# The softplus of the stick-breaking rounds as a rounded and a low part

## What was changed

The softplus is rounded by ScalarE into a tile of its own (`soft_hi`), VectorE subtracts that from the plain softplus into `soft_lo`, and the product with the triangular matrix of -1 and 0 is made twice, with the rounded and with the low part. The triangular matrix is copied once into a rounded tile, `later_keys`. The softplus has two buffers in place of three, the parts one each. The sum of earlier rounds (L722) and GpSimd's running sum stay plain. New semaphores order the copy, the subtraction and the products; their names in two lists are left out below.

```diff
@@ -369,7 +369,9 @@
     pos_i = turns
     m.clear(top=A_Y, end=A_T)
     q, k, v = m.take(2, S), m.take(2, S), m.take(2, NB, P)
-    soft, run, aw = m.take(3, 2, HALF), m.take(2, 2, HALF), m.take(2, 2, HALF)
+    soft, soft_hi = m.take(2, 2, HALF), m.at("soft_hi", m.top, F32R, 2, HALF)
+    m.top += 2 * HALF
+    run, aw = m.take(2, 2, HALF), m.take(2, 2, HALF)
     so_three = m.take(3, S)
     ao = Split(m.at("attended_hi", A_Y, F32R, DC, S), m.at("attended_lo", A_Y + DC * S, F32R, DC, S))
     m.clear(top=A_T)
@@ -382,6 +384,8 @@
         return rows_order[t // MLA_H]
 
     small = m.take(3, T)
+    soft_lo = m.at("soft_lo", m.top, F32R, 2, HALF)
+    later_keys = m.at("later_keys", A_CONST + C_LVL + -C_LVL % 8 + 2 * P, F32R, P)
     osum, first_sum, peak, gains = m.take(HALF), m.take(HALF), m.take(T, 2), m.take(DC)
     dg = m.at("diagonals", A_CONST + C_LVL + -C_LVL % 8, F32, 2, P)
     sums = (first_sum, osum)
@@ -711,10 +715,13 @@
 
             def sums_of(u):
                 i, g, kb, c0 = plan.rounds[u]
-                pe.wait_ge(sp_ready, u + 1)
-                for e in range(2):
-                    mm = pe.matmul(z_ps[u % 2][:, e, c0:HALF], m.c(C_NGEQ), soft[:, u % 3, e, c0:HALF], start=False, stop=True,
-                                   skip_group_check=True)
+                if u == 0:
+                    pe.wait_ge(keys_ready, 1)
+                pe.wait_ge(soft_low, u + 1)
+                for part in (soft_hi, soft_lo):
+                    for e in range(2):
+                        mm = pe.matmul(z_ps[u % 2][:, e, c0:HALF], later_keys, part[:, e, c0:HALF], start=False, stop=True,
+                                       skip_group_check=True)
                 if not plan.begins(u):
                     c1 = plan.rounds[u - 1][3]
                     pe.wait_ge(sum_ready, plan.sums(u - 1))
@@ -1008,11 +1015,18 @@
                     if u < U:
                         c0 = plan.rounds[u][3]
                         yield plan.time(u, 0.3)
-                        part = soft[:, u % 3, :, c0:HALF]
+                        part = soft[:, u % 2, :, c0:HALF]
                         act.wait_ge(low_done, u + 1)
                         act.activation(part, part, ACT.Exp).then_inc(exp_done, 1)
                         act.wait_ge(exp_done, u + 1)
                         act.activation(part, part, ACT.Ln, bias=1.0).then_inc(ln_done, 1)
+                        yield plan.time(u, 0.7)
+                        if u == 0:
+                            act.activation(later_keys, m.c(C_NGEQ), ACT.Copy).then_inc(keys_ready, 1)
+                        act.wait_ge(sp_ready, u + 1)
+                        if u >= 1:
+                            act.wait_ge(arg_ready, u)
+                        act.activation(soft_hi[:, :, c0:HALF], part, ACT.Copy).then_inc(soft_high, 1)
 
             def latent():
                 yield T_LOW + 1.0
@@ -1214,7 +1228,7 @@
                         continue
                     yield plan.time(u, 0.75)
                     i, g, kb, c0 = plan.rounds[u]
-                    new, old, part = run[:, u % 2], run[:, (u - 1) % 2], soft[:, u % 3]
+                    new, old, part = run[:, u % 2], run[:, (u - 1) % 2], soft[:, u % 2]
                     pool.wait_ge(sp_ready, u + 1)
                     if u >= 2:
                         pool.wait_ge(arg_ready, u)
@@ -1317,12 +1331,12 @@
             def stick():
                 for u in range(U):
                     i, g, kb, c0 = plan.rounds[u]
-                    part, z = soft[:, u % 3, :, c0:HALF], z_ps[u % 2][:, :, c0:HALF]
+                    part, z = soft[:, u % 2, :, c0:HALF], z_ps[u % 2][:, :, c0:HALF]
                     yield plan.time(u, 0.1)
                     dve.wait_ge(z_done, u + 1)
-                    if u >= 3:
-                        dve.wait_ge(arg_ready, u - 2)
-                        dve.wait_ge(sum_ready, plan.sums(u - 3))
+                    if u >= 2:
+                        dve.wait_ge(soft_low, u - 1)
+                        dve.wait_ge(sum_ready, plan.sums(u - 2))
                     dve.tensor_scalar(part, z, SB_LIM, None, ALU.min).then_inc(low_done, 1)
                     if u >= 2 and plan.ends(u - 2):
                         yield plan.time(u, 0.25)
@@ -1330,6 +1344,9 @@
                     yield plan.time(u, 0.6)
                     dve.wait_ge(ln_done, u + 1)
                     dve.tensor_tensor(part, z, part, ALU.max).then_inc(sp_ready, 1)
+                    yield plan.time(u, 0.85)
+                    dve.wait_ge(soft_high, u + 1)
+                    dve.tensor_tensor(soft_lo[:, :, c0:HALF], part, soft_hi[:, :, c0:HALF].bitcast(F32), ALU.subtract).then_inc(soft_low, 1)
                 yield plan.time(U + 1, 0.25)
                 keep(U - 1)
 
```

More of the change, by code:

```diff
@@ L470, in first_block @@
                "v_turned", "v_kept", "v_out", "kr_in", "staged_a", "staged_b", "z_done", "low_done", "exp_done", "ln_done",
-               "sp_ready", "sum_ready", "arg_ready", "a_ready", "av_done", "o_kept", "tab_in", "lat_squared", "lat_added",
+               "sp_ready", "soft_high", "soft_low", "keys_ready", "sum_ready", "arg_ready", "a_ready", "av_done", "o_kept", "tab_in", "lat_squared", "lat_added",
                "lat_summed", "lat_logged", "lat_rooted", "lat_scaled", "lat_hi", "lat_lo", "k_turned", "k_rope",
@@ L482, in first_block @@
             unit_kept, stored_a, stored_b, stored_c, v_turned, v_kept, v_out, kr_in, staged_a, staged_b, z_done, low_done,
-            exp_done, ln_done, sp_ready, sum_ready, arg_ready, a_ready, av_done, o_kept, tab_in, lat_squared, lat_added,
+            exp_done, ln_done, sp_ready, soft_high, soft_low, keys_ready, sum_ready, arg_ready, a_ready, av_done, o_kept, tab_in, lat_squared, lat_added,
             lat_summed, lat_logged, lat_rooted, lat_scaled, lat_hi, lat_lo, k_turned, k_rope, product_done, kept, q_turned,
```

## The program it belongs to

```python
def stick_breaking_block(q_blk, k_pre, v_pre, t0):
    z = jnp.einsum('bqhd,bkhd->bhqk', q_blk, k_pre).astype(jnp.float32) * SB_SCALE
    strict = s_idx[None, :] < t_idx[:, None]
    sp = jnp.where(strict, jax.nn.softplus(z), 0.0)
    excl = lax.cumsum(sp, axis=3, reverse=True) - sp
    log_a = jax.nn.log_sigmoid(z) - excl
    a = jnp.where(strict, jnp.exp(log_a), 0.0)
    return jnp.einsum('bhqk,bkhd->bqhd', a.astype(v_pre.dtype), v_pre)
```

## Where the time went without the edit

| | before |
|---|---|
| median of 3 runs | 3321.08 us (3318.97 to 3322.14) |
| the profiled execution | 3326.65 us |
| its span | 3324.9 us |
| TensorE matmul busy | 3175.3 us (96%) |
| VectorE busy | 1482.7 us (45%) |
| ScalarE busy | 1152.6 us (35%) |
| GpSimd busy | 742.8 us (22%) |
| product of the softplus, L716 | first start 119.6 us, last 544.5 us |

### Profiler output for the unedited kernel

One profiled execution on the slowest core, in us unless ns is written; L12 is line 12 of the kernel. 1 busy time (PEld: TensorE's weight loads), 2 busy tenths in 40 slices (PEclk: granted clock), 3 DMA queues, 4 the chain that ended last, 5 costly groups with the idle time before them and its releaser, 6 DMA issues. The chain is left out here.

```text
span 3324.9 us, 36569 instructions
## 1 busy us (share of the span) xinstructions
PE 3175.3 (96%) x14817; PEld 2461.7 (74%) x14817; DVE 1482.7 (45%) x1852; ACT 1152.6 (35%) x1690; POOL 742.8 (22%) x352
## 2 busy tenths in 40 slices
PE   6999999999999999998999999999999999999997
PEld 4765544677888888877667778888777678888885
DVE  4113345555222232476366766666645322333245
ACT  4234444333121211342463333333444442323233
POOL 2222111153222222243121010102111112222234
PEclk9999999999999999999999999999999999999998
DMA  3212000031111111234432121212433343132124
GB/s 117 108 45 83 32 1 16 1 129 57 45 51 50 46 51 45 69 111 147 108 121 83 39 69 50 67 58 79 137 111 106 115 152 114 58 114 102 57 92 136
DMA packets 113822, 263.50 MB, mean 79 GB/s; under 512 B 9208, under 2 KB 50424, under 8 KB 113528
## 3 DMA queue, kind: packets, MB, share of 16 engines
q1 hardware_dynamic: 104440, 228.93, 21.2%
q10 hardware_dynamic: 9216, 32.25, 2.4%
HBM read 199.80 MB, written 60.29 MB: 78 GB/s over the span
## 5 line engine op out<-in xcount | busy, mean ns | idle before, releaser
L1209 POOL TENSOR_TENSOR w_lo<-raw,w_hi 128x1024 fp32r<-128x1024 f32 x114 | 276.2, 2423 | 734.7 <-ACT w_hi L954 687.9
L1927 PE MATMUL psum<-normed_hi,w_hi 128*128 128x512 f32 x984 | 424.6, 432 | 13.2 <-PEq L184 7.6
L2429 POOL TENSOR_TENSOR w_lo<-raw,w_hi 128x1024 fp32r<-128x1024 f32 x64 | 172.6, 2697 | 973.0 <-ACT w_hi L1569 973.0
L1929 PE MATMUL psum<-normed_hi,w_lo 128*128 128x512 f32 x984 | 389.3, 396 | 0.0
L1928 PE MATMUL psum<-normed_lo,w_hi 128*128 128x512 f32 x984 | 387.9, 394 | 0.0
L3021 POOL TENSOR_TENSOR w_lo<-raw,w_hi 128x1024 fp32r<-128x1024 f32 x64 | 158.8, 2481 | 468.4 <-ACT w_hi L1569 467.8
L1569 ACT ACTIVATE w_hi<-raw 128x1024 fp32r<-128x1024 f32 x128 | 135.4, 1058 | 360.2 <-PE psum L2924 309.9
L1569 ACT ACTIVATE buffer<-psum,par 128x512 f32<-128x512 f32 (+1 forms) x191 | 134.0, 703 | 340.5 <-PE psum L1929 246.3
L2922 PE MATMUL psum<-normed_hi,w_hi 128*128 128x512 f32 x608 | 239.1, 393 | 12.1 <-PEq L184 8.0
L2924 PE MATMUL psum<-normed_hi,w_lo 128*128 128x512 f32 x608 | 238.2, 392 | 0.0
L2923 PE MATMUL psum<-normed_lo,w_hi 128*128 128x512 f32 x608 | 238.1, 392 | 0.0
(11 more groups left out here) (404 smaller groups left out, 6216.4 us busy)
## 6 DMA issues: line engine op xcount, KB each, us to landing
raw<-in_w_in SPq DMA_DIRECT2D x75, 512.0 KB, 4.2
raw<-in_w_mlp SPq DMA_DIRECT2D x72, 512.0 KB, 3.6
scratch_in<-buffer ACTq DMA_DIRECT2D x59, 512.0 KB, 2.7
buffer<-scratch_in SPq DMA_DIRECT2D x42, 512.0 KB, 4.6
raw<-in_w_gate SPq DMA_DIRECT2D x40, 512.0 KB, 3.7
buffer<-scratch_y SPq DMA_DIRECT2D x20, 512.0 KB, 7.9
raw<-in_w_br SPq DMA_DIRECT2D x20, 512.0 KB, 3.7
raw<-in_w_o SPq DMA_DIRECT2D x16, 512.0 KB, 3.7
```

The costliest lines, as they stand in the source:

```text
L1209: pool.tensor_tensor(ws.lo[:, n % 2], raw[:, n % 2], ws.hi[:, n % 2].bitcast(F32), ALU.subtract).then_inc(w_lo, 1)
L1927: pe.matmul(out, hi, xh, start=k == 0, stop=False)
L1929: mm = pe.matmul(out, lo, xh, start=False, stop=k == DC - 1)
L2429: pool.tensor_tensor(ws.lo[:, n % 2], raw[:, n % 2], ws.hi[:, n % 2].bitcast(F32), ALU.subtract).then_inc(w_lo, 1)
```

## On the chip

Slower: a run takes 0.78% more time than it did.

The change makes the kernel slower: 3347.95 us median of four runs (3344.58 to 3351.58) against 3321.61 us before, a ratio of 1.0078 (95% interval 1.0060 to 1.0095). The profiled execution after took 3345.49 us, its span is 3343.7 us.

The account below looks back on a forecast made before the run. TensorE was taken to bound the rounds beside the input projections, the round's own chain later ones. Full stage -11 us, bound late rounds +14 us and the rest +5 us gave +8 us: 3329 us, range 3311 to 3346 us.

Parts of the forecast that it names:

- The full stage gives 11 us: Some 18 rounds beside the input projections, about 12 full ones: 1 us less TensorE work per full round, about 11 us back.
- The two steps cost 2.3 us in a late round, priced by operations of the same size: Between maximum and products: ScalarE copy priced by the logarithm (1.06 us), VectorE subtraction by the maximum (1.23 us), nothing hiding them.
- The shorter product gives back 0.9 us in such a round: In a bound late round the shorter product returns 0.9 us of the steps' 2.3 us, so it grows about 1.4 us.
- Some 12 of 30 late rounds pay 1.4 us each, the others 5 us together: Late rounds: some 12 bound, worth 10 full ones, +14 us; the rest, partly covered by latent attention's slack, +5 us.
- The shift reaches the end: After the rounds: work starts later by the summed +8 us, and TensorE, busy nearly throughout, passes it to the end.
- The other side (most rounds have over 1.4 us of slack, about 3313 us): Late rounds: only three or four pay, the full stage's gain stays, about 3313 us; faster by over 0.2% had chance 0.25.

## Review

### Why the forecast had the direction but not the size

The main cause: the two new steps, the rounding copy on ScalarE and the subtraction on VectorE, stand between the maximum and the product in every round, and in the late rounds TensorE has too little else to do to hide that wait. With the plain product put back, behind the maximum, and both steps still made, the kernel took 3318.5 us, a ratio of 0.9996 (0.9986 to 1.0007) to before; with the products rounded and shorter but no step before them (the maximum writes the rounded tile, and the rounded part is added twice in place of the low part) it took 3292.1 us, 0.9918 (0.9902 to 0.9934). By the ratios, taken of 3321.6 us, the shorter product alone is worth 27 us (0.0082), and the two steps on the path cost 53 us (1.0078 less 0.9918), which leaves the measured +26 us. The forecast's own terms come to 20 us (11 us, and 0.9 us in each of ten full late rounds) and 28 us (2.3 us in each of these ten, and 5 us for the rest): both were too low, and the cost by far the more.

Point by point, for a forecast of 3329 us (3311 to 3346 us) and 3348.0 us measured:

- **The full stage gives 11 us.** It held, nearly in size. While the input projections fill TensorE, the longer chain hides behind them, and the 21st round's scores start 9.5 us earlier.
- **The two steps cost 2.3 us in a late round, priced by operations of the same size.** This is the step that failed, by its size. Their own lengths were right (1.06 us and 1.21 us), but in two rounds from 420 us on the product started 3.0 and 3.7 us behind the maximum, where before it was 0.05 us. GpSimd's running sum starts on the same event as the copy and lasts up to 2.4 us, and the traces show VectorE held meanwhile where its inputs lie in SBUF: in the late rounds a subtraction of 1,024 columns took 1.2 us alone and up to 2.4 us beside the sum, and an operation of 0.29 us took 2.40 us and ended 0.1 us behind it. With that sum made to wait for the subtraction, the kernel took 3333.4 us, 1.0041 in place of 1.0078: some 12 us of the loss. The forecast priced the subtraction by the maximum, one of whose inputs lies in PSUM, and did not ask what else runs at that moment. The minimum (its input in PSUM, its output in SBUF) took its usual 1.21 us beside such a sum, at 416.95 us in the trace before. The Trainium skill, "SBUF — State Buffer", section "Who interferes with whom", says that a VectorE instruction with two SBUF inputs contends with a GpSimd instruction that reads SBUF, and one with at most one such input outside the two-port modes does not. The traces agree: the subtraction's 2.4 us against 1.2 us, and the minimum's unchanged 1.21 us.
- **The shorter product gives back 0.9 us in such a round.** Without the two steps it gave 0.8 us (a round of 6.90 us in place of 7.69 us), in nearly every late round of full width, 15 us in all where the forecast had 9 us. Behind the two steps it gave back nothing in the full round from 424 to 436 us and the products after it: TensorE had waited 4.8 us, its granted clock was 0.51 from 435.8 to 441.0 us, and the two rounded products took 1.87 us, about as long as the plain one; the product behind them took 3.47 us in place of 1.88 us, so 1.6 us more were lost. With products that add nothing put into that wait the granted clock from 400 to 440 us was 0.96 in place of 0.84, the lengths were 1.03 and 1.88 us, and the last round started 6 us less late, although the whole time (3340.0 us, 1.0065) can't be told from the change's. The Trainium skill, "TensorE: Matmul & The Clock Gate", section "HAM oscillation — how this bites in real kernels", describes waits that send the array to its lower clock, 1.2 in place of 2.4 GHz, so that the work behind them starts slow; the trace agrees with a granted clock of 0.51, the lower level, and 3.47 against 1.88 us.
- **Some 12 of 30 late rounds pay 1.4 us each, the others 5 us together.** The late rounds took 35 us in place of 19 us. The number was about right and the price was not: from one maximum to the next, eleven rounds grew by 1.3 to 5.3 us, 3.3 us on average, and the others by 1 us together. Nine rounds between 330 and 409 us paid next to nothing. In the first of them TensorE, busy with the latent attention's projections, came to the product 3.8 us behind the maximum, and had done so at 3.7 us before the change. Two rounds at 300 to 330 us paid 10.5 us together, four at 409 to 459 us 15.5 us, the last twelve 9.4 us. In the two early ones VectorE had over 4 us of the latent attention's normalization between maximum and subtraction (in the first from 301.7 to 306.9 us). In the second, ScalarE's part of that normalization kept the copy back as well. Moving the subtraction ahead of VectorE's part took 3 us off there in the trace and nothing that shows off the time (1.0075), so that place is no main cause.
- **The shift reaches the end.** It held: the last round was 25.7 us late, the MLP's first matmul 26.0 us, and the medians differ by 26.3 us.
- **The other side (most rounds have over 1.4 us of slack, about 3313 us)** was right for the middle rounds only. Its own terms, 11 us gained and three or four rounds at 1.4 us, give 3314 to 3316 us.

What is left once GpSimd's sum waits is 41 us, from 3292 us without the two steps to 3333 us. One trace of each splits it: from the 20th round's maximum to the 48th's they differ by 39 us, of which 33 us lie between a maximum and its product and 6 us behind the products. Of the 33 us, 9.6 us fall to the two rounds at 300 to 330 us. The 6 us are made up of five rounds with slow products, such as the one with 3.47 us, that lose 8 us, and others that win 2 us back. How much of it the time of the whole kernel would give back stays open: a kernel with both the later sum and the filled wait was not run, nor one that keeps the low part and writes the rounded tile from the maximum.

### What to carry to other kernels

A split of an operand in a rounded and a low part pays where TensorE is full, and costs where the product waits for that operand: read the place from what the product's wait ends on, round by round, and not from TensorE's busy share. Here the rounded product is worth 27 us when its input is written rounded by the operation that makes it and the low part is left out, and costs 26 us when the low part needs a copy and a subtraction first. Price a new step on VectorE with what else its releasing event starts: here a GpSimd sum released together with it stood in the way of VectorE's subtraction, whose inputs both lie in SBUF, and releasing the GpSimd sum behind it was worth some 12 us.

### What was not expected of the hardware

- VectorE's operation of 128x128 from SBUF to SBUF took 0.29 us alone and 2.40 us beside a GpSimd sum of 2.34 us; they ended within 0.1 us of each other. It was in the trace of before as well: the same operation (L1408) took 2.40 us twice there, at 424.82 and 432.93 us, each time beside a sum of 2.34 us.
- Behind a wait of 4.8 us the next matmuls ran at half pace for over 5 us (435.87 to 441.05 us, granted clock 0.51): a longer wait took back what the shorter product would have given.
- The same full round took 6.90 us without the two steps, 7.69 us before and 12.16 us after (423.71 to 435.87 us), although the two steps together are 2.3 us long.
